# Two decoder layers on one core: norms made token-major by TensorE, sample attention in column strips, and one meeting per stage

**Profiler page.** One profiled execution on the slowest core, in us unless ns is written; L12 is line 12 of the kernel. 1 busy time (PEld: TensorE's weight loads), 2 busy tenths in 40 slices (PEclk: granted clock), 3 DMA queues, 4 the chain that ended last, 5 costly groups with the idle time before them and its releaser, 6 DMA issues. The chain is left out here.

```text
span 5014.3 us, 78540 instructions
## 1 busy us (share of the span) xinstructions
PE 4091.1 (82%) x30622; PEld 3544.5 (71%) x30622; DVE 2958.1 (59%) x5464; ACT 1601.4 (32%) x2972; POOL 1225.9 (24%) x856
## 2 busy tenths in 40 slices
PE   6956384856799999999979654948567999999998
PEld 5945383755699888877779444847456998888776
DVE  2064635498688766644420646355986887666444
ACT  2131211228633333322221312112285333333222
POOL 2300021210025544423322001112000255443332
PEclk9976686878999999999989667779789999999999
DMA  3211001202569999978721200012025799998786
GB/s 108 66 50 40 2 12 44 70 10 122 191 218 356 365 337 336 328 255 314 267 76 58 68 15 2 11 44 79 10 126 195 252 363 351 338 340 306 271 313 247
DMA packets 362024, 871.83 MB, mean 174 GB/s; under 512 B 25728, under 2 KB 180160, under 8 KB 357792
## 3 DMA queue, kind: packets, MB, share of 16 engines
q1 hardware_dynamic: 250848, 464.67, 27.3%
q0 software_dynamic: 110592, 402.70, 21.3%
q10 hardware_dynamic: 320, 1.05, 0.1%
HBM read 805.56 MB, written 61.58 MB: 173 GB/s over the span
## 5 line engine op out<-in xcount | busy, mean ns | idle before, releaser
L2214 PE MATMUL ps<-w_split,c_split 128*128 128x512 f32 x4608 | 1105.8, 393 | 0.0
L154 PE MATMUL ps<-x_split,w_split 128*128 128x384 f32 (+1 forms) x3104 | 1017.6, 328 | 79.8 <-PEq L130 49.9
L2214 PEld LDWEIGHTS ps<-w_split,c_split 128*128 128x128 f32 x4608 | 855.1, 188 | 251.4 <-issue 82.2
L156 PE MATMUL ps<-x_split,w_split 128*128 128x384 f32 (+1 forms) x3104 | 1002.1, 323 | 0.0
L155 PE MATMUL ps<-x_split,w_split 128*128 128x384 f32 (+1 forms) x3104 | 1001.2, 323 | 0.0
L154 PEld LDWEIGHTS ps<-x_split,w_split 128*128 128x128 f32 x3104 | 586.8, 189 | 176.1 <-issue 91.5
L155 PEld LDWEIGHTS ps<-x_split,w_split 128*128 128x128 f32 x3104 | 587.0, 189 | 5.4
L156 PEld LDWEIGHTS ps<-x_split,w_split 128*128 128x128 f32 x3104 | 586.6, 189 | 0.0
L2302 DVE CUSTOM_DVE_ANT_0 arena<-arena 128x1024 f32<-128x1024 f32 x384 | 467.9, 1220 | 47.4 <-DMA arena<-pk_u_rows,arena 26.9
L2129 ACT CAST w_split<-arena 128x1024 fp32r<-128x1024 f32 x256 | 268.7, 1050 | 644.0 <-PE ps L2214 643.7
L2176 POOL DMA_INDIRECT arena<-pk_u_rows,rows_sb x256 | 334.1, 1305 | 483.9 <-DVE arena L2302 468.3
(11 more groups left out here) (432 smaller groups left out, 5974.3 us busy)
## 6 DMA issues: line engine op xcount, KB each, us to landing
arena<-pk_u SPq DMA_DIRECT2D x256, 512.0 KB, 7.3
arena<-pk_v SPq DMA_DIRECT2D x256, 512.0 KB, 6.3
g_scratch<-arena SPq DMA_DIRECT2D x24, 2048.0 KB, 6.3
arena<-w_in SPq DMA_DIRECT2D x28, 1024.0 KB, 5.4
arena<-g_scratch SPq DMA_DIRECT2D x32, 768.0 KB, 11.5
x_split<-g_scratch SPq DMA_DIRECT2D x32, 768.0 KB, 11.5
arena<-pk_wq SPq DMA_DIRECT2D x16, 1024.0 KB, 6.2
arena<-cache_k SPq DMA_DIRECT2D x32, 256.0 KB, 2.7
```

Source lines behind the costliest of these rows:

```text
L154: pe.matmul(out, lhi, rhi, start=(n == 0), stop=False)
L156: last = pe.matmul(out, llo, rhi, start=False, stop=(n == len(terms) - 1))
L2214: done = pe.matmul(ps[:, 1 + 2 * j + n, :], c_of[hc], vs[:, s, hv, n * 512:(n + 1) * 512], start=first and m == 0, stop=last and m == 2, s ...
```

**Timings so far.**

| what | value |
|---|---|
| median of 3 runs | 5017.39 us |
| the profiled execution, its own time | 5016.14 us |
| its span in the profile | 5014.3 us |
| mean granted clock of TensorE | 0.892 |
| VectorE busy | 2958.1 us (59%) |
| ScalarE busy | 1601.4 us (32%) |
| POOL busy | 1225.9 us (24%) |
| DMA, mean over the span | 174 GB/s |

**Computes.**

```python
def trunk_layer(x, ...):
    h = rms_norm(x, P['rms_mix_g']) @ P['w_in']          # 1024 -> 1024 | 1032 | 1536 columns
    oA, ... = rwkv7_mixer(hA, ...)                       # 4 heads x 64
    oB, ... = gdn_mixer(hB, ...)                         # 4 heads x 64
    q = rms_norm(...); k = rms_norm(...)                 # 4 heads x 2 x 64, v 4 x 128
    oC = diff_attention(q, k_all, v_all, lam, rel_bias, q_off)
    oC = (rms_norm(oC, P['df_subln_g']) * (1.0 - lam_init))
    x = x + jnp.concatenate([oA, oB, oC], axis=-1) @ P['w_out']
    return x + peer_ffn(rms_norm(x, P['rms_ffn_g']), ...)   # 128 x 128 experts, top 16 of 8 heads

def l2norm(x):  return x * lax.rsqrt(jnp.sum(x * x, axis=-1, keepdims=True) + eps)
def rms_norm(x, g):  return x * lax.rsqrt(jnp.mean(x * x, axis=-1, keepdims=True) + eps) * g
# rwkv7_mixer: kk = l2norm(heads(k * rw_kk)); decay = exp(-exp(w)); y = (y - mu) * rsqrt(var + 64e-5) ...
# gdn_mixer:   q = l2norm(...); k = l2norm(...); o = rms_norm(o, dn_norm_g) * silu(z)
# diff_attention: p = softmax(q k' / 8 + bias) for two halves; (p[0] - lam * p[1]) @ v
```

**Modification.**

1. Stages. `stage` becomes an object that gives semaphores one of two names in turn. A stage's semaphores are cleared by POOL after the block's own meeting, and the second meeting is left out. It is kept (`stage.meet()`) after the first stage, at the end of a layer's pass, and at the end.
2. Samples' attention. A head's scores go to their own 32 partitions (16 of them used), so that the tiles of scores and weights have 128 rows in place of 64. The values' product is turned round: the attention weights, laid out by sample in a tile that POOL clears first, are the stationary side with 32 columns, and a page of values of a head is the moving side with 128 columns; four heads go to four strips of 32 output partitions and four samples accumulate in one. The result is tokens by channels and is turned back at the end. The page numbers of all samples are read, and the pages of the first two are loaded, in the stage before.
3. Norms in RWKV preparation, delta preparation and final norms. `means_of` makes the squares the stationary side (128 channels x 128 tokens) against two columns of the mean matrix, so a mean stands once for each token, tokens as partitions: 20, 40 or 60 columns in place of 1152, 2304 or 4608. Root and reciprocal work on these. `spread_over` brings them back: a column, broadcast, is the stationary side against the identity. The RWKV stage's running sum becomes one `tensor_tensor_scan` with factors that are 0 at the first token of a chunk, which POOL fills, and its operations on k come ahead of the norm.
4. w_out. Its first two chunks are loaded in the stage of the final norms, and ScalarE's first cast comes ahead of its copies of the mixers' output.
5. Experts. v is loaded by ScalarE's queue, at the head of a block's round, in place of SP's.

```diff
-        for s in sems:
-            nc.gpsimd.sem_clear(s)
-        nc.all_engine_barrier()
+        self.release()
+        for s in sems:
+            nc.gpsimd.sem_clear(s)
+        self.held = ctx
+    def meet(self):
+        self.nc.all_engine_barrier()
+        self.release()
...
+            def load_pages(sp, b, m, ids, arrived):
+                for j, pid in enumerate(ids[b]):
+                    src = t[("cache_k", "cache_v")[m]][bass.ds(pid, 1), L].rearrange("o a t h n -> (o a t) (h n)")
+                    sp.dma_start(pages[b % NPG][:, m, j, :], src).then_inc(arrived, 16)
...
                         for h in range(H):
-                            pe.matmul(ps[0:64, 2 + b % 2, 0:PAST], QX[:, b, h, :], KTb[:, b % 2, h, :], start=(h == 0), stop=(h == 3))
+                            pe.matmul(ps[32 * h:32 * h + 32, 2 + b % 2, 0:PAST], QX[:, b, h, :], KTb[:, b % 2, h, :], start=True, stop=True, skip_group_check=True)
...
-                        for h in range(H):
-                            o = ps[:, 6, h * 64 + b * NEW:h * 64 + (b + 1) * NEW]
-                            for j in range(PAGES):
-                                pe.matmul(o, pages[b % NPG][:, 1, j, h * P:(h + 1) * P], PTs[:, b % 2, j, h, :], start=(j == 0), stop=False)
-                            last = pe.matmul(o, hC[0:64, 4, 1024 + h * P:1024 + (h + 1) * P], PTs[0:64, b % 2, 2, h, :], start=False, stop=True)
+                        for j in range(PAGES + 1):
+                            for h in range(H):
+                                o = ps[32 * h:32 * h + 32, 6, (b // 4) * P:(b // 4 + 1) * P]
+                                w, v = ((PTz[:, b % 4, j, h, :], pages[b % NPG][:, 1, j, h * P:(h + 1) * P]) if j < PAGES else
+                                        (PTz[0:64, b % 4, 2, h, :], hC[0:64, 4, 1024 + h * P:1024 + (h + 1) * P]))
+                                last = pe.matmul(o, w, v, start=(b % 4 == 0 and j == 0), stop=(b % 4 == 3 and j == PAGES), skip_group_check=True)
...
+                    pe.wait_ge(oc_rows_out, 1)
+                    for g in range(2):
+                        last = pe.transpose(ps[:, 7, g * P:(g + 1) * P], oc_rows[:, g * P:(g + 1) * P], C("ident"))
+                    last.then_inc(oc_turned, 1)
...
+            def means_of(pe, out, at_, squares, weights):
+                for i, t0 in enumerate(FROM):
+                    last = pe.matmul(out[:, at_ + 2 * i:at_ + 2 * i + 2], squares[:, t0:t0 + P], weights, start=True, stop=True)
+                return last
+            def spread_over(pe, main, own, roots, at_, per, tiles=range(TILES)):
+                n = P // per
+                for i in tiles:
+                    out, one = (main[:, i * P:(i + 1) * P], C("ident")) if i < TILES - 1 else (own, C("ident")[:, P - SAMP:P])
+                    for hf in range(per):
+                        r = roots[:, at_ + 2 * i + hf:at_ + 2 * i + hf + 1].broadcast_to([P, n])
+                        last = pe.matmul(out[hf * n:(hf + 1) * n], r, one, start=True, stop=True, skip_group_check=True)
+                return last
...
-                    for u, (j, q) in enumerate(halves):
-                        act.wait_ge(kk_mm, u + 1)
-                        act.activation(t2[:, j, q * HN:(q + 1) * HN], ps[:, u, 0:HN], ACT.Copy, scale=float(HD), bias=EPS).then_inc(root_ready, 1)
-                    act.wait_ge(root_ready, 4)
-                    act.activation(flat(t2), flat(t2), ACT.Sqrt).then_inc(root_ready, 1)
+                    act.wait_ge(kk_mm, 1)
+                    act.activation(roots, ps[:, 0, 0:20], ACT.Copy, scale=float(HD), bias=EPS).then_inc(root_ready, 1)
+                    act.wait_ge(root_ready, 1)
+                    act.activation(roots, roots, ACT.Sqrt).then_inc(root_ready, 1)
...
-                    src, dst = sig, cumA
-                    for n in range(6):
...
+                    st.link(dve.tensor_tensor_scan(flat(cumB), fresh, flat(sig), 0.0, ALU.mult, ALU.add))
...
+                    hi_of(act, 0, raw, wo_in, hi_ready)
                     for k in range(KC):
                         act.copy(x_part(0)[:, k], cat[:, k]).then_inc(cat_hi, 1)
-                    for g in range(D // WCH):
+                    for g in range(1, D // WCH):
...
+                    def load_v(b):
+                        act.wait_ge(v_ready, b - 1)
+                        act.dma_start(v_raw[:, b % 2], vv[b // 2, b % 2]).then_inc(v_in[b % 2], 16)
...
                     for b in range(BLOCKS):
+                        if b + 2 < BLOCKS:
+                            load_v(b + 2)
```

More of the change, by code:

```diff
@@ L118, in constants, with __init__, __call__, release @@
     return c, buckets, future
-@contextmanager
-def stage(nc, *names):
-    with ExitStack() as ctx:
-        sems = [ctx.enter_context(nc.semaphore(n)) for n in names]
+class Stages:
+    def __init__(self, nc):
+        self.nc, self.held, self.turn = nc, None, 0
+    @contextmanager
+    def __call__(self, nc, *names):
+        ctx = ExitStack()
+        self.turn = 1 - self.turn
+        sems = [ctx.enter_context(nc.semaphore(f"{n}_{'ab'[self.turn]}")) for n in names]
         with nc.Block() as block:
             yield (block, *sems)
+        self.release()
         for s in sems:
             nc.gpsimd.sem_clear(s)
-        nc.all_engine_barrier()
+        self.held = ctx
+    def release(self):
+        if self.held is not None:
+            self.held.close()
+        self.held = None
+    def meet(self):
+        self.nc.all_engine_barrier()
+        self.release()
 class Steps:
@@ L286, in _ @@
                 st.did(dve.memset(bias_own[:, :, :], NEG))
+                st.did(dve.memset(bias_s[:, :], 0.0))
                 st.settle()
@@ L305, in _ @@
                     pe.matmul(ps[:, 2 * h + 1, 0:REL - 512], relb_bc[:, h], onehot[:, 512:REL], start=True, stop=True).then_inc(rel_mm, 1)
+        stage.meet()
         f_u = [ctx.enter_context(nc.semaphore(f"f_u{b}")) for b in range(RING)]
@@ L878, in trunk @@
             lw = slot(33)[:, 0:512]
+            roots = slot(33)[:, 576:596]
+            fresh = slot(24)
             halves = [(j, q) for j in range(2) for q in range(2)]
@@ L907, in _ @@
                     pe.wait_ge(act_out, 12)
[L908 to L909 removed]
+                    for j in range(2):
+                        last = means_of(pe, ps[:, 0], 10 * j, t1[:, j], per_half)
+                    last.then_inc(kk_mm, 1)
                     pe.wait_ge(rk_ready, 2)
                     for u, (j, q) in enumerate(halves):
[L912 removed]
+                        pe.matmul(ps[:, 4 + u, 0:HN], C("head_mean"), t2[:, j, q * HN:(q + 1) * HN], start=True, stop=True).then_inc(rk_mm, 1)
+                    pe.wait_ge(inv_ready, 1)
+                    for j in range(2):
+                        last = spread_over(pe, ps[:, 1 + j], ps[:, 3, j * SAMP:(j + 1) * SAMP], roots, 10 * j, 2)
+                    last.then_inc(kk_spread, 1)
                 @block.scalar
@@ L1161, in _ @@
                     pe.wait_ge(sqn_ready, 1)
-                    for u in range(8):
-                        i, (j, q) = u // 4, halves[u % 4]
-                        pe.matmul(ps[:, u, 0:HN], C("head_mean"), ch(24 + i)[:, j, q * HN:(q + 1) * HN], start=True, stop=True).then_inc(mm_done, 1)
+                    for u in range(4):
+                        last = means_of(pe, ps[:, 0], 10 * u, ch(24 + u // 2)[:, u % 2], per_half)
+                    last.then_inc(mm_done, 1)
+                    pe.wait_ge(inv_ready, 1)
+                    for u in range(4):
+                        last = spread_over(pe, ps[:, 1 + 3 * (u // 2) + u % 2], ps[:, 3, u * SAMP:(u + 1) * SAMP], roots2, 10 * u, 2)
+                    last.then_inc(root_spread, 1)
                     pe.wait_ge(g_ready, 1)
-                    pe.wait_ge(root_ready, 9)
                     for hf in range(2):
@@ L1172, in _ @@
                             n = rhs.shape[1]
-                            last = pe.matmul(ps[p, 0, at_:at_ + n], C(mat)[p], rhs, start=True, stop=True)
+                            last = pe.matmul(ps[p, 6, at_:at_ + n], C(mat)[p], rhs, start=True, stop=True)
                     last.then_inc(gsum_done, 1)
@@ new lines, in _ @@
+                    for j in range(2):
+                        means_of(pe, ps[:, 7], 10 * j, sqg[:, j], per_half)
+                    pe.wait_ge(sq_ready, 2)
+                    for h in range(H):
+                        last = means_of(pe, ps[:, 7], 20 + 10 * h, sq4[:, h], C("all_mean")[:, 0:2])
+                    last.then_inc(mm_done, 1)
+                    pe.wait_ge(inv_ready, 1)
+                    for j in range(2):
+                        last = spread_over(pe, ps[:, 5 + j], ps[:, 4, (4 + j) * SAMP:(5 + j) * SAMP], rgc, 10 * j, 2)
@@ new lines, in _ @@
+                    last.then_inc(spread_done, 1)
+                    pe.wait_ge(yc_ready, 4)
+                    for h in range(H):
```

(15 more changed lines are left out.)

278 lines of the change are left out of this document (154 added, 124 removed).

**Estimate beforehand.** It took TensorE (82% busy) as the bound overall, but VectorE's chain in three small stages. Terms 28 + 84 + 36 + 12 + 25 + 9 + 0 = 194 us off 5016.1 gave 4822 (4823 on the median's scale), range 4770 to 4895.

**Outcome.** The edit saved 4.3% of the run time.

The changed kernel takes 4800.45 us (median of 4 runs, 4794.09 to 4806.37) against 5018.51 of the kernel before on the same chip: a ratio of 0.9572, 95% interval 0.9557 to 0.9587. The forecast was 4823. The profiled execution took 4806.01 us, its span 4804.2.

A forecast was written before the change was run, and what follows sets the result against it.

The forecast's parts named there:

- What bounds the kernel: Whole kernel: TensorE busy 82% of the span; gains read per stage, from VectorE's chain, TensorE's attention queue and w_out's start.
- Second meeting, 28: Stage ends: leaving out the second meeting in 34 of 38 stages gains 28 us (24 to 34).
- Samples' attention, 84: Samples' attention: strips and early pages shorten rounds from 10.3 to 6.2 us and the start; gain 84 us over two layers.
- RWKV, 36: RWKV preparation: small reciprocal, scan and earlier k operations gain 18.5 us, doubled 36 (28 to 42).
- delta, 12: Delta preparation: small reciprocal, TensorE taking VectorE's place on the path; gain 12 us (24 gained to 6 lost).
- Final norms, 25: Final norms: three turns through three engines replace VectorE's long reciprocals; gain 25 us over two layers (12 to 40).
- w_out, 9 gained: w_out: TensorE starts 7.4 us into the stage instead of 12; gain 9 us over two layers (6 to 11).
- Experts, 0: Expert stage: moving V's loads to ScalarE's queue changes nothing, 0 us (gain 5 to loss 50).
- Rival 3: Expert stage: V's transfers on their own queue squeeze the gathers of U rows, costing 204 us, total 5027; chance 0.05.
- Rival 1: Rebuilt stages: slow TensorE takes gains back through low clock, dear spreading and half-as-good strips; gain 126, total 4891; chance 0.20.
- Rival 2: Samples' attention: strips do not run side by side, 22 us lost instead of 84 gained, total 4929; chance 0.05.
- The sum, 194: Whole kernel: all seven terms together gain 194 us, from 5016.1 to 4822, or 4823 on the median's scale.

**Why the prediction was right, point by point.**

- **What bounds the kernel**: right. Each gain came where its stage's own row had put it, and the expert stage moved by 0.3%.
- **Second meeting, 28**: right for the pauses, which add up to 34.6 us over the 34 stages of the kernel before (32 by the forecast), too small in what undoing it costs, 44 to 49. Missed was TensorE's clock behind a pause: over both layers 4.0 us of it in the delta products and 6.8 in the final norms. In the table above that gain stands with these stages.
- **Samples' attention, 84 against 107**: the mechanism was right, the size was not. The term that was mis-sized is the round, 6.2 for 3.96, and in it the keys at 1.97: I took them from a stage at the low clock and kept that level, though I named 4.5 as the end at full clock. With the old values' product put back the level is the low one again. The split of the gain was wrong too: it had 9 us a layer for the start by early pages; they gave 2.0 of the 8.5, and the rest came without them, by SP's line from the page numbers read early.
- **RWKV, 36 against 41, and delta, 12 against 14**: right. The scan took 2.50 us, as chosen. A spreading pass took 0.065 and 0.084 us for 0.12; a mean's pass 0.118 at a clock of 1.00 and 0.217 at 0.50, for 0.15. In the delta stage the two errors cancel.
- **Final norms, 25 against 33**: right in its steps. Missed were the 3.4 us a layer that the missing pause gives back through TensorE's clock, as the run with the second meeting shows; spreading was a little shorter too (3.79 us for the last one where the forecast had 5).
- **w_out, 9 gained against 9 lost**: the step that failed, "cast 1.9, POOL 4.5, copies and VectorE until 7.3 beside them". They do not run beside each other: VectorE's rests ended 16.2 us into the stage, and with the old order of ScalarE's work 6.2 us into it. The trace before had a row for it that I did not look for, the norm stage's rests beside the same work of POOL's, with a longest one of 4.38 us for a median of 0.68:

```profile
L398 DVE TENSOR_TENSOR x_split<-arena,x_split x40: 410/676/4383, 52.9 to 3430.8; 128x512 fp32r<-128x512 f32 x32, 128x256 fp32r<-128x256 f32 x8
```

- **Experts, 0 against 5 lost**: inside its bounds. Rival 3 named the place, VectorE's waits for rows of u, but not the way: it needed a longer landing, and the median landing fell. The price was 5 us a layer against the same kernel without the move, and not 204 in all. The Trainium skill, DMA: Bandwidth & Descriptors, Issuing engines are not separate DMA queues, says that issuing from several engines saves only issuing time. The rows agree in that the move brought no gain.
- **Rival 1** (the low clock takes it back) was the wrong way round in the attention, where the change raised the clock from 0.64 to 0.78. In the delta preparation it did not (0.58 to 0.56), and there the means took 8.69 us where the forecast had 6. **Rival 2** fell with the 1.00 us for 24 passes.
- **The sum, 194 against 210**: closer than its terms. The terms that came out better gave 39 us more than forecast, 23 of them in the attention; w_out and the experts gave 23 less. That these partly cancel is luck.

**What to carry to other kernels.**

Before work is put "beside" other work on VectorE and GpSimd, look at the longest time of an operation in its line, not the median: one that is as long as its neighbour's operation points to a lock, and an added wait can then make a kernel faster, as it did here. The changed kernel has one more such row, in the queries (L1871: median 0.94 us, longest 5.29); whether it costs anything was not tried. A rebuilt product can change the level of TensorE's clock for all that stands around it: take durations for a forecast from rows at the clock that the new stage will have. Of a start that is late, see what the issuing queue does first: here reading numbers, not moving data.

**What the runs showed of the hardware.**

- A blocked operation of VectorE's waits for what is left of POOL's and then takes nearly its own time: 5.04 us, 4.42 of them until POOL's end, for one of 0.75. It is not a sharing of pace. A 128x1024 product with one SBUF tile is blocked too (5.03 us), one with an operand from TensorE's sums is not (0.35 us at most).
- With a pause of 1.4 us put back ahead of them, the delta products began at TensorE's lower level (0.50 in place of 1.00), the final norms had 0.50 in their first 10 us in place of 0.68 and 0.66, and the two stages took 2.0 and 3.4 us longer.
- At full clock 24 passes in four strips take 1.00 us. At each change between strips and whole width, and from strips with 128 rows to strips with 64, the weight load waits a little:

```profile
369.78 0.38 PEld L822 LDWEIGHTS ps<-arena 128*32 128x32 f32 x16 [0.20 <-issue]
370.35 0.15 PEld L822 LDWEIGHTS ps<-arena 64*32 64x32 f32 x8 [0.20 <-issue]
370.71 0.86 PEld L787 LDWEIGHTS ps<-cst,arena 128*128 128x128 f32 x8 [0.20 <-issue]
371.73 0.16 PEld L798 LDWEIGHTS ps<-arena 128*32 128x32 f32 x8 [0.17 <-issue]
```

  The Trainium skill, TensorEngine Tiling (Array Packing), Key Properties, says that a change of tiling mode drains the engine. The 0.17 to 0.20 us fit that and are somewhat more than the 0.13 that the forecast gave it; no row shows a drain by name.
